# The normalisation of x moved beside the first head of a fused encoder layer

**Profile.** The page is one execution under the profiler, slowest core; times in us unless marked ns, Lnnn a source line. Parts: engine busy times, 40 slices in busy tenths (PEclk is TensorE's granted clock), DMA queues, the critical chain, the costliest instruction groups (busy, mean ns, idle before and its releaser), DMA issues. The chain is left out here.

```text
span 2336.6 us, 59307 instructions; the slowest of 8 cores (2311.5 to 2336.6 us)
## 1 busy us (share of the span) xinstructions
PE 2061.1 (88%) x16682; PEld 1294.2 (55%) x16682; DVE 1458.0 (62%) x3998; ACT 1335.6 (57%) x3120; POOL 900.0 (39%) x1790
## 2 busy tenths in 40 slices
PE   3247999889999999899999999898789999999998
PEld 2123666567666666666666666666444555555444
DVE  4426877676876877877776787684354444444464
ACT  6524877677777677777777777678452111111164
POOL 1225555555555555555555555452100000000036
PEclk9998999999999999999999999999899999999999
DMA  8643447436526436535544544543861322322013
GB/s 279 217 107 96 88 86 117 84 71 123 98 74 127 95 77 126 99 78 116 105 83 99 103 92 92 101 92 46 129 162 29 46 37 32 44 39 32 1 45 127
DMA packets 203694, 215.63 MB, mean 92 GB/s; under 512 B 78896, under 2 KB 139696, under 8 KB 203248
## 3 DMA queue, kind: packets, MB, share of 16 engines
q0 software_dynamic: 114000, 82.26, 25.6%
q1 hardware_dynamic: 89376, 129.57, 18.1%
HBM read 248.68 MB, written 36.70 MB: 122 GB/s over the span
## 5 line engine op out<-in xcount | busy, mean ns | idle before, releaser
L624 PE MATMUL psum<-W,hT 128*128 128x512 bf16 (+1 forms) x3200 | 917.7, 377 | 107.1 <-DMA hT<-hT_scr 66.3
L792 ACT ACTIVATE PT<-psum 128x512 bf16<-128x512 f32 x1088 | 628.0, 603 | 108.0 <-PE psum L697 102.5
L723 PE MATMUL psum<-V,PT 128*128 128x129 bf16 x4352 | 429.4, 221 | 43.1 <-ACT PT L792 38.5
L723 PEld LDWEIGHTS psum<-V,PT 128*128 128x128 bf16 x4352 | 324.6, 99 | 225.5 <-issue 83.4
L697 PE MATMUL psum<-QTz,KT 128*128 128x256 bf16 x2176 | 419.2, 275 | 0.0
L624 PEld LDWEIGHTS psum<-W,hT 128*128 128x128 bf16 x3200 | 280.3, 99 | 176.5 <-issue 134.0
L1562 ACT ACTIVATE sgC<-psum 128x436 bf16<-128x436 f32 (+1 forms) x110 | 58.8, 534 | 396.8 <-PE psum L1473 396.8
L697 PEld LDWEIGHTS psum<-QTz,KT 128*128 128x128 bf16 x2176 | 192.2, 98 | 135.5 <-issue 2.6
L1623 DVE TENSOR_TENSOR x<-psum,x 128x1024 f32<-128x1024 f32 x136 | 166.4, 1224 | 90.2 <-PE psum L1487 89.0
L1487 PE MATMUL psum<-Wd,actT 128*128 128x512 bf16 x748 | 180.4, 379 | 4.6 <-DVE x L1623 4.6
L1473 PE MATMUL psum<-mixT,Wu 128*128 128x436 bf16 (+1 forms) x880 | 181.2, 349 | 3.4 <-DVE actT L1616 3.4
(11 more groups left out here) (162 smaller groups left out, 3702.1 us busy)
## 6 DMA issues: line engine op xcount, KB each, us to landing
hT<-hT_scr SPq DMA_DIRECT2D x128, 512.0 KB, 4.3
W<-w_in POOLq DMA_DIRECT2D x32, 512.0 KB, 6.9
KcT<-ckT POOLq DMA_DIRECT2D x64, 256.0 KB, 5.6
Vc<-cvp POOLq DMA_DIRECT2D x64, 256.0 KB, 7.0
xt<-x_own SPq DMA_DIRECT2D x17, 512.0 KB, 5.8
k_own<-kf SPq DMA_DIRECT2D x136, 64.0 KB, 1.7
v_own<-zy SPq DMA_DIRECT2D x136, 64.0 KB, 1.9
xtc<-x_own SPq DMA_DIRECT2D x17, 512.0 KB, 7.8
```

Source lines behind the costliest of these rows:

```text
L624: mm = e.matmul(bank(b, 0, w), lhsT=hT[:, u % HT_SLOTS, 1 if kind == "O" else 0, kt, :], rhs=W[:, h % 2, kt, c0:c0 + w], start=(kt == 0), ...
L723: mm = e.matmul(bank(ob, m * 129, (m + 1) * 129), lhsT=PT[:, n % 4, k * 256 + m * 128:k * 256 + (m + 1) * 128], rhs=V[:, h % 2, 2 * g + k, ...
L792: e.activation(out=PT[:, n % 4, 0:w], in_=bank(b, 0, w), func=AF.Exp, scale=0.125).then_inc(exp_done, 1)
```

**Timings so far.**

| what | us |
|---|---|
| median of 3 runs (lowest, highest) | 2343.48 (2343.33, 2343.94) |
| the profiled execution, device time | 2338.14 |
| its span, slowest core (core 3) | 2336.6 |
| spans of the 8 cores | 2311.5 to 2336.6 |
| TensorE busy | 2061.1 (88%) |
| VectorE, ScalarE, GpSimd busy | 1458.0, 1335.6, 900.0 |
| stage 1, to the first fetch of stage 2 | 109 |
| first projection of stage 2 starts | 136.20 |
| the emptying of Y of step 16 of head 0 starts | 311.63 |

**Reference program.**

```
h   = rmsnorm(x, g_mix)
z   = h @ w_in                      # q, k, v of two attentions and three gates
o_a = differential attention        # two softmax maps per head, chunk-causal; samples also read a cache
o_r = retention                     # rotary, decayed state
x   = x + (sigmoid(g_a) * o_a + sigmoid(g_r) * o_r) @ w_o
x   = x + SwiGLU(rmsnorm(x)) ; x = x + gate(rmsnorm(x)) * (p @ w_ple)
```

**Modification.** Stage 1 is dissolved. Its work stands in stage 2, in head 0, as items H (turn block n, 1024 columns, of weight nothing in the merge), SQ (ScalarE's scale of block n), HB (VectorE's product) and HE (emptying of the turned block).

- Blocks go by n: n = 2t is the other block of step t, 2t + 1 the own block, 32 the sample block. H of blocks 0 and 1 stand first; step u turns block 2u + 2 after half of O and block 2u + 3 after X.
- The turned block goes from PSUM straight into `hT`, which the projections of head 0 read. SyncE stores it from there to `hT_scr`, which heads 1 to 7 fetch. Banks 2 and 5 hold turned blocks until block 32: the scores rotate over two banks, the sums use one, as long as that lasts.
- Twelve normed blocks can be in flight: 4 places, and 8 in the place of the next head's W, up to block 23. So GpSimd loads W of head 1 at steps 11 to 14 instead of 2 to 8. The gain lies in the place of the key cache, whose first loads go from steps 11 and 13 to steps 15 and 16.
- SQ of block n is dated -12 + 3.5n planned us, but at least 6 us ahead of its turn and not before its place is free.
- SyncE asks for x of blocks 0 to 4, the identity and the gain ahead of the constants; ScalarE asks for block n + 3 after the scale of block n, from n = 2.
- The fetch is split in two halves of 0.25 MB, each for step u + 2: the other half after O of step u, the own half after Y of step u. The key write goes one step later, ahead of these; the value write stands behind them.
- The lambda chain of the constants (K0) is dated 5.0 planned us instead of standing first.

```diff
     part("O", 0, 1)
+    if u < SAMP - 1:
+        items.append((("H", 2 * u + 2), 1024))
...
     part("X", 0, 1, 2, 3)
+    if u < SAMP:
+        items.append((("H", 2 * u + 3 if u < SAMP - 1 else 2 * SAMP), 1024))
...
+    fill = [(("H", n), 1024, 0) for n in range(2)]
+    fill += [x + (0 if x[0][0] == "H" else x[1] if u < NSTEP else TAIL if x[1] else 0,) for u in range(NSTEP + 3) for x in fill_items(u)]
...
+NX, NB = 5, 4
+HB_SLOT = [n % 12 if n < 24 else n % NB for n in range(2 * SAMP + 1)]
+def hb_before(n):
+    return max([v + 1 for v in range(n) if HB_SLOT[v] == HB_SLOT[n]], default=0)
+def norm_times(turned):
+    return {n: max(turned[hb_before(n) - 1] + US if hb_before(n) else -10 ** 9, min(turned[n] - 6 * US, (NORM_FIRST + NORM_EACH * n) * US))
+            for n in turned}
+NORM_FIRST, NORM_EACH = -12.0, 3.5
...
+    order.append((5.0 * US, ("K0",)))
+    for n, at in norm_times({item[1]: end for end, item in TENSOR if item[0] == "H"}).items():
+        order += [(at, ("SQ", n)), (at + 2.2 * US, ("HB", n))]
...
-            norm_phase(st, **env)
-        with ExitStack() as st:
...
+    def load_x(e, q, n):
+        if n <= 2 * SAMP:
+            t, j = h_step(n)
+            q.wait_ge(hb_done, n - NX + 1)
+            e.dma_start(out=xt[:, n % NX, :], in_=(x_oth if j else x_own)[t * 128:(t + 1) * 128, :]).then_inc(xt_in[n % NX], 16)
...
+            def fetch_hT(u, j):
+                t = u % NOWN
+                if NOWN <= u < NSTEP and (j == 0 or t < SAMP):
...
+                    v = u - HT_SLOTS if j == 0 or (u - HT_SLOTS) % NOWN < SAMP else u - HT_SLOTS - 1
+                    q.wait_ge(proj_filled, fill_no("O" if j else "Y", *divmod(v, NOWN)) + 1)
+                    e.dma_start(out=hT[:, u % HT_SLOTS, j, :, :], in_=hT_scr[2 * t + j].rearrange("p (k c) -> p k c", k=8)).then_inc(
+                        ht_in[j][u % HT_SLOTS], 16)
+            def store_hT(t, j):
+                if j == 0 and t <= SAMP or t < SAMP:
+                    q.wait_ge((h_own, h_oth)[j], t + 1)
+                    e.dma_start(out=hT_scr[2 * t + j], in_=hT[:, t % HT_SLOTS, j, :, :].rearrange("p k c -> p (k c)")).then_inc(
+                        scr_out[j][t % HT_SLOTS], 16)
...
+                if u < NOWN:
+                    store_hT(u + 1, 1)
+                    store_hT(u + 1, 0)
...
-                if 1 <= u < NSTEP - HT_SLOTS + 1:
-                    fetch_hT(u + HT_SLOTS - 1)
+                if u:
+                    write_keys(u - 1)
+                fetch_hT(u + HT_SLOTS, 1)
...
-                q.wait_ge(kf_done, u + 1)
-                e.dma_start(out=k_own[tok, h * 128:(h + 1) * 128], in_=kf[:, u % 2, :]).then_inc(k_out[u % 2], 16)
+                fetch_hT(u + HT_SLOTS, 0)
...
+            def turn_normed(n):
+                t, j = h_step(n)
+                q.wait_ge(hb_done, n + 1)
+                q.wait_ge((h_own, h_oth)[j], t)
+                for kt in range(8):
+                    mm = e.transpose(out=h_bank(n)[:, kt * 128:(kt + 1) * 128], in_=hb_row(n)[:, kt * 128:(kt + 1) * 128],
+                                     identity=ident[:, :])
+                mm.then_inc(h_filled, 1)
...
+            def block_scale_x(n):
+                k = slice(n % NX, n % NX + 1)
+                q.wait_ge(xt_in[n % NX], 16 * (n // NX + 1))
+                q.wait_ge(h_filled, hb_before(n))
+                q.wait_ge(hb_done, n - NX + 1)
+                e.activation(out=hb_row(n), in_=xt[:, n % NX, :], func=AF.Square, accum_out=ssq[:, k]).then_inc(sx_done, 1)
...
+                if n >= 2:
+                    load_x(e, q, n + 3)
+            def evict_normed(n):
+                t, j = h_step(n)
+                q.wait_ge(h_filled, n + 1)
+                q.wait_ge(scr_out[j][t % HT_SLOTS], 16 * (t // HT_SLOTS))
+                e.activation(out=hT[:, t % HT_SLOTS, j, :, :], in_=h_bank(n).rearrange("p (k c) -> p k c", k=8), func=AF.Copy).then_inc(
+                    (h_own, h_oth)[j], 1)
...
+            def normalise_x(n):
+                k = n % NX
+                q.wait_ge(rx_done, n + 1)
+                q.wait_ge(xt_in[k], 16 * (n // NX + 1))
+                e.scalar_tensor_tensor(out=hb_row(n), in0=xt[:, k, :], scalar=rsq[:, k:k + 1], in1=gvec, op0=ALU.mult,
+                                       op1=ALU.mult).then_inc(hb_done, 1)
...
+                if h == 1:
+                    q.wait_ge(h_filled, 24)
...
+                    if h == 0 and 11 <= t < 15:
+                        load_weights(1, 2 * t - 22)
+                    if 2 <= t < 10 and t % 2 == 0 and 0 < h < NH - 1:
                         load_weights(h + 1, t - 2)
...
-                    if h == 0 and t in (11, 13):
-                        load_cache((t - 11) // 2)
+                    if h == 0 and t >= SAMP - 1:
+                        q.wait_ge(hb_done, 2 * SAMP + 1)
+                        load_cache(t - SAMP + 1)
```

More of the change, by code:

```diff
@@ L239, in fill_no, with fetch_counts, banks_of_scores, banks_of_sums @@
     return 50 * h + 3 * t + "OXY".index(kind)
+def fetch_counts(first):
+    return {(other, u): sum(1 for v in range(u % HT_SLOTS, u + 1, HT_SLOTS) if v >= first and not (other and v % NOWN == SAMP))
+            for other in (False, True) for u in range(NSTEP)}
+FETCHED = fetch_counts(NOWN)
+def banks_of_scores():
+    place, last = {item: n for n, item in enumerate(TENSOR)}, {}
+    out = []
+    for n, tile in enumerate(sorted(TILE, key=TILE.get)):
+        b = SCORE_BANKS[n % 2] if place["S", *tile] < place["H", 2 * SAMP - 2] else SCORE_BANKS[n % 3]
+        out.append((b, last.get(b)))
+        last[b] = n
+    return out
+def banks_of_sums():
+    place, last, out = {item: n for n, item in enumerate(TENSOR)}, {}, {}
+    for end, n in sorted(BLOCK_END.items(), key=lambda x: x[1]):
+        first = ("V", "P", *end[1:], 0) if len(end) == 3 else ("V", "C", end[1], end[3], 0)
+        b = SUM_BANKS[0] if place[first] < place["H", 2 * SAMP] else SUM_BANKS[n % 2]
+        out[end] = (b, last.get(b, 0))
+        last[b] = n
+    return out
+SCORES, SUMS = banks_of_scores(), banks_of_sums()
+TURN_BANKS = (SCORE_BANKS[2], SUM_BANKS[1])
+OWN_BY_SCALAR = 0
 GA_RING, R_RING, Q_RING = 12, 11, 11
@@ L336, in build_program @@
     return nc
[L339 to L443, removed]
@@ L508, in attention_phase, with hb_row @@
     mixb = sb(st, "mixb", [128, MERGE_RING, 128], BF16)
+    flat = mixT[:, :, :].rearrange("p h c -> p (h c)")
+    first = NOWN * 128
+    xt = flat[:, first:first + NX * 2 * D].bitcast(F32).rearrange("p (n c) -> p n c", n=NX)
+    hb = flat[:, first + NX * 2 * D:first + NX * 2 * D + NB * D].rearrange("p (n c) -> p n c", n=NB)
+    def hb_row(n):
+        s = HB_SLOT[n]
+        return hb[:, s, :] if s < NB else W[:, 1, s - NB, :]
+    ident_f = flat[:, first + (2 * NX + NB) * D:first + (2 * NX + NB) * D + 256].bitcast(F32)
+    gvec = KcT[:, :, :].rearrange("p a c -> p (a c)").bitcast(F32)
+    sums_at = first + (2 * NX + NB) * D + 256
+    ssq, lnq, rsq = [flat[:, sums_at + 2 * NX * k:sums_at + 2 * NX * (k + 1)].bitcast(F32) for k in range(3)]
     def sems(*names):
@@ L556, in sums_bank, with h_bank, h_step @@
     def sums_bank(end):
-        return SUM_BANKS[(BLOCK_END[end] - 1) % len(SUM_BANKS)]
+        return SUMS[end][0]
+    def h_bank(n):
+        return bank(TURN_BANKS[0 if n % 2 == 0 and n < 2 * SAMP else 1]).bitcast(BF16)
+    def h_step(n):
+        return (n // 2, 0 if n == 2 * SAMP or n % 2 else 1)
     last_tile = {}
@@ L642, in turn @@
                 hold_shared(("T", h, t))
+                q.wait_ge(pads_set, 1)
                 q.wait_ge(knb_done, u + 1)
@@ L745, in tensor_engine @@
                     project(*item)
+                elif kind == "H":
+                    turn_normed(*item[1:])
                 elif kind == "T":
@@ L835, in scalar_engine @@
                 kind = item[0]
-                if kind in ("Oe", "Xe", "Ye"):
+                if kind == "SQ":
+                    block_scale_x(*item[1:])
+                elif kind == "HE" and (h_step(item[1])[1] or item[1] < OWN_BY_SCALAR):
+                    evict_normed(*item[1:])
+                elif kind == "K0":
+                    lambdas()
+                elif kind in ("Oe", "Xe", "Ye"):
                     evict(kind[0], *item[1:])
@@ L1039, in vector_engine @@
                 kind = item[0]
-                if kind == "D1":
+                if kind == "HB":
+                    normalise_x(*item[1:])
+                elif kind == "HE" and h_step(item[1])[1] == 0 and item[1] >= OWN_BY_SCALAR:
+                    evict_own(*item[1:])
+                elif kind == "K0":
+                    constants()
+                elif kind == "D1":
                     norms(*item[1:])
```

108 lines of the change are left out of this document (71 added, 37 removed).

**Estimate beforehand.** TensorE was taken to bound heads 1 to 7 (0.92 busy), so head 0's delay is not made up. Head 0 ending at 242.5 instead of 312 (-69.5) plus -32 gave -101.5: 2242 us, range 2205 to 2285.

**After the run.** The kernel now needs 4.4% less time.

The changed kernel took 2235.34 us, the median of 4 runs (2228.46 to 2261.41), beside 2343.40 for the kernel before on the same chip: ratio 0.9559 (95% interval 0.9478 to 0.964). Forecast were 2242 us and 2205 to 2285. In two of these runs, the profiled one among them, cores 4 to 7 had a lower granted clock (0.957 to 0.979; in the profiled one cores 0 and 1 too, 0.97), so I read the rows of core 3, whose clock was not disturbed (0.984, span 2223.5 us); the same kernel run again took 2229.81 us, ratio 0.9512 (0.949 to 0.9534).

A forecast was written before the change was run, and what follows sets the result against it.

The forecast's parts named there:

- The start: Up to the end of step 0: W lands at 29 us, step 0 ends at 47 instead of 150.4; bounds 40, 53.
- Steps 1 to 8: Head 0: ScalarE busiest at 77.7 us, over 0.92 gives 84.5 against 82.5; bounds 78 and 97.
- Steps 9 to 16: Head 0: new work of ScalarE, VectorE and TensorE makes them 111 us against 79.1; bounds 91 and 122.
- The uneven load: Head 0, steps 9 to 16: six blocks in the first 1.6 steps, five in the next 2.9; 73 us, then 38.
- Heads 1 to 7: After head 0: earlier fetches remove three quarters of the 43.0 us of hT waits, -32 us; bounds -43 and 0.
- An ask of ScalarE at 0.33 us: Head 0: each of ScalarE's 28 asks for x takes 0.33 us, as SyncE's asks for x did.
- the slower rival: Head 0: ScalarE's asks for x stall it, at 6.74 us an ask 2422 us in all; chance 0.05.
- The exclusion of VectorE and GpSimd: Head 0, rival: each product takes 0.74 us more, 10.5 us on top in steps 1 to 8, 2252 us; chance 0.13.
- The fetches gain nothing: Heads 1 to 7, rival: another wait on SyncE's queue holds the fetches, 43 us stay, 2274 us; chance 0.10.
- The norms hide: Head 0, rival: steps keep 82.5 and 79.1 us, head 0 ends at 208.6, all hT waits go: 2197 us; chance 0.15.

The follow-up runs named there:

- Without the scale: The changed kernel without ScalarE's square, Ln and Exp of each block, the product taking the constant 1 as scale: 2215.39 us, the shorter of two runs.
- the blocks spread out: The changed kernel with normed blocks dated 6 planned us apart instead of 3.5: 2231.26 us, ratio 0.9523 against the kernel before.
- the ablations: The changed kernel without ScalarE's square, Ln and Exp, without VectorE's product, and without both: 2215.39, 2220.27 and 2213.57 us.
- without the product: The changed kernel without VectorE's product of x with scale and gain, the squares being turned instead: 2220.27 us.
- without either: The changed kernel without ScalarE's scale (one 128x1 Exp stays) and without VectorE's product, zeros being turned: 2213.57 us.
- the fetch order alone: The kernel before with only the hT fetches and the key write moved as in the change: 2284.94 us, ratio 0.9747.
- another start: The changed kernel with first transfers reordered (small constants behind two x blocks, large ones behind W) and GpSimd's fills waiting for the identity's cast: 2231.12 us, ratio 0.9519.

**Why the prediction was right, and where its steps were not.**

The sign and the places of the gain were right, and the sum was 12 us short: -101.5 forecast, -113.1 on core 3 (spans 2336.6 and 2223.5). That it came so close is in part luck, since the terms missed in both directions: step 0 ended 7 us later than forecast, while steps 1 to 8, steps 9 to 16 and heads 1 to 7 each came out about 6 us shorter.

- **The start: mis-sized by 7 us.** Step 0 ended at 54.2, not 47, just outside the bound of 53. W was to land at 29 because two queues shared the transfer engines; three did. From 0 to 36 us SyncE's queue used 0.476 of them, GpSimd's 0.426 and ScalarE's 0.062, so W's own 13.7 us became 0.426 x 36 = 15.3 and the first projection started at 34.99. The constants were all in at 50.53, not 44. The transfer engines were full to 44 us, as the sum had it; the step that failed took the last constant to land when the transfer time is used up:

```profile
36.00:44.00 8.00, 8.00 (x45) 4.25 (x44) 0.00 (x0) 2.33 (x4) 0.00 (x0) 1.00 0.94 305
44.00:48.00 4.00, 1.21 (x13) 0.59 (x10) 0.00 (x0) 0.00 (x0) 0.00 (x0) 1.00 0.17 56
```

From 10.58 to 38.08 us SyncE took 3.55 to 5.54 us for each of six asks, and the last constants were asked for from 40.23 us on. Why they took 9 us more to land is not shown. The first and last of the six asks, and the first instruction that needed all constants:

```profile
10.58 4.51 SPq L589 DMA_DIRECT2D chn<-c_chn  x1
...
32.54 5.54 SPq L589 DMA_DIRECT2D kf<-lam_q  x1
...
50.53 0.29 DVE L935 TENSOR_TENSOR An<-kf 128x128 f32<-128x128 f32 x1 [14.90 <-DMA G<-g_k]
```

- **Steps 1 to 8: 78.8 us for 84.5.** The busiest engine was to be ScalarE at 77.7 us over 0.92. VectorE came out busy 72.78 of 78.80, which is the 0.92, and ScalarE only 64.29. But that busy time leaves out what the forecast counted in: the gaps within a scale and the asks, which an engine that runs its list in order does not fill with other work. Idle before Ln and before Exp, last column:

```profile
L807 ACT ACTIVATE mixT<-mixT,epsT 128x1 f32<-128x1 f32 x17 | 5.0, 295 | 1.6
L809 ACT ACTIVATE mixT<-mixT 128x1 f32<-128x1 f32 x17 | 3.4, 203 | 1.6
```

  With these 3.2 us and at most 17 x 0.33 = 5.6 us of asks, ScalarE was taken up for at most 73.1 us, as long as VectorE. So the term that was mis-sized is ScalarE's sum, by 4.6 us or more, and no one price explains it. Without the scale ScalarE was busy 64.29 - 38.30 = 26.0 us less; with the gaps a scale took 29.2/17 = 1.72 us, not 1.88 (it starts beside the instruction ahead of it, so its rows still span 1.84). The old work came to some 30 us, 38.30 less 8.0 for eight emptyings, not 31.9. And an ask starts beside the Exp ahead of it, so it costs less than its 0.33 us:

```profile
76.88 1.07 ACT L804 ACTIVATE W<-mixT 128x1024 bf16<-128x1024 f32 x1
...
78.52 0.20 ACT L809 ACTIVATE mixT<-mixT 128x1 f32<-128x1 f32 x1
78.59 0.36 ACTq L552 DMA_DIRECT2D mixT<-x_oth  x1
```

  And the 82.5 us that the new work was laid beside were not there to be filled: 25 of them were the late fetch.
- **Steps 9 to 16: 104.5 us for 111.** The uneven load was the wrong step: with the blocks spread out the stretch took 106.5, and ScalarE's sum taken evenly, 95.9/0.92 = 104.2, would have met the 104.5. What holds is that the sums of three engines (90.09, 85.86 and 82.23 us) meet in a fixed order; the ablations, alone and together, show it.
- **Heads 1 to 7: -37.9 us for -32.** The waits for hT went from 43.0 us to none, and 13.9 of it, a third and not a quarter, ran into PT. That alone would leave -29; TensorE was also busy 10.4 us less (1179.87 for 1190.28), which the forecast did not have and no run explains.
- **An ask of ScalarE at 0.33 us** was right, and the slower rival fell with it: 28 asks of 0.33 to 0.38 us.
- **The exclusion of VectorE and GpSimd**, a rival, was to lengthen each product by 0.74 us. The 28 products of head 0 took 21.6 + 17.2 us, 1.39 each against 1.28, so 0.10 more, 3 us in all, and its 2252 us did not come. The wait fell on GpSimd's side. Its 85 instructions of steps 1 to 8 took 53.69 us after the change and 55.76 without the scale, but 43.14 without the product and 41.62 without either; in steps 9 to 16 they took 48.26 and 48.40 against 42.07 and 42.06. So each of the 17 and 11 products cost GpSimd some 0.6 us, and GpSimd had room for it. One of its groups in steps 1 to 8, after the change and without the product:

```profile
L1221 POOL TENSOR_TENSOR GA<-Eg,gsubs 128x128 f32<-128x128 f32 x8 | 7.2, 905 | 5.2 <-ACT Eg L879 5.1
L1217 POOL TENSOR_TENSOR GA<-Eg,gsubs 128x128 f32<-128x128 f32 x8 | 3.8, 474 | 10.7 <-ACT Eg L879 10.7
```

  The rule of the Trainium skill (SBUF — State Buffer, Who interferes with whom), that a VectorE instruction with two SBUF inputs and a GpSimd instruction that reads SBUF exclude each other, agrees in sign with these rows; as a bound of the kernel it did not come.
- **The fetches gain nothing** fell with the fetch order alone: -58 us. **The norms hide** fell too: steps 1 to 16 took 183.3 us, not 161.6, and are 46 us longer than with the same fetch order and no norms (136.9).

**What to carry to other kernels.**

Before costing work into a stretch, ask whether the stretch's length is work or one wait, and what it is without that wait: here 25 of 82.5 us of "free" room was a late fetch. Moving the fetch alone gave 58 us, and the much larger rewrite 55 us on top of it; in the other order the shares are different, since the rewrite takes head 0's fetches away. Where several engines stand near the same load, taking work off one shows little (3.6 us for 20 or 26 us of work); take it off together before a cause is named. Before comparing busy times, add the gaps and asks that an engine in strict order cannot fill. A queue's place decides more than its price: an ask of 0.3 to 0.4 us cost 24 us in one place, behind writes that wait. And an exclusion of two engines need not show on the engine whose new work causes it.

**What the runs showed of the hardware that was not expected.**

The cast of the identity (128x128, f32 to bf16) took 0.23 us in the kernel before and 7.47 us after the change, beside a row of GpSimd fills that began 0.1 us later and ended at 12.12:

```profile
4.73 7.47 DVE L917 CAST ident<-mixT 128x128 bf16<-128x128 f32 x1 [3.54 <-DMA mixT<-c_ident]
...
4.84 0.27 POOL L1252 MEMSET V<- 128x132 bf16 x1
...
9.41 2.71 POOL L1259 MEMSET QTz<- 128x3072 bf16 x1
```

In the kernel with another start, whose fills wait for it, it took 0.23 us again. The Trainium skill (SBUF — State Buffer, Who interferes with whom) says that a cast can take both ports and then excludes GpSimd's instructions. The rows agree that the two exclude each other; by the recorded starts the cast came 0.1 us first, and yet it ended (12.20) behind the last of eight fills in a row. It cost nothing here, since the first projection waited for W.
